# Sparse-attention decoder layer on eight cores: values placed one unit later in TensorE's static order

## What was changed

Only `plan()` changes, and with it the order in which TensorE meets values, scores and pieces. Before, values of any unit up to m could stand in the slot behind the scores of unit m when the cost model found room. Now only values of units up to m-2 can, whose exponential the scores of unit m have waited for already; values of unit m-1 or m are not put there, unless the ring of four buffers forces it (which takes a unit three behind). The condition `v_must` is computed ahead, and is itself the same.

```diff
             while True:
                 vk, vu = TILE[nv]
                 v_ready = 1e9
-                if nv <= m:
+                v_must = nv <= m and (m - nv >= NPT - 1)
+                if nv <= m - 2 or v_must:
                     v_ready = exp_end[nv]
                     if vu in (0, len(SEL[vk])) and nv:
                         v_ready = max(v_ready, osb_end[(vk, 0) if vu else (vk - 1, 1)])
-                v_must = nv <= m and (m - nv >= NPT - 1)
```

## What the kernel has to compute

```python
s_c = einsum('btgrd,bngd->bgrtn', q, k_cmp) * scale - slopes * d_c     # compressed blocks
p_c = where(ok_c, softmax(s_c), 0);  o_c = einsum(p_c, v_cmp)
imp = einsum('bgrtn,nj->bgtj', p_c, overlap)                           # importance of 256 blocks
top_val, top_idx = top_k(where(causal, imp + 1e4 * forced, -1), 16)
...
p_s = softmax(where(ok_s, q @ k_sel[top_idx] * scale - slopes * d_s, NEG_INF));  o_s = p_s @ v_sel[top_idx]
p_w = softmax(where(ok_w, q @ k_win * scale - slopes * d_w, NEG_INF));           o_w = p_w @ v_win
return g0 * o_c + g1 * o_s + g2 * o_w
```

## Baseline

| | |
|---|---|
| median of 3 runs | 2784.88 us (2777.37 to 2818.76) |
| profiled execution | 2778.99 us, span of the slowest core 2777.9 us |
| spans of the 8 cores | 2750.5 to 2777.9 us, granted clock 0.940 to 0.947 |
| TensorE busy | 2269.3 us (82%) |
| ScalarE busy | 1751.7 us (63%) |
| VectorE busy | 1152.5 us (41%) |
| GpSimd busy | 531.1 us (19%) |

### One profiled run, no edit

One profiled execution on the slowest core, in us unless ns is written; L12 is line 12 of the kernel. 1 busy time (PEld: TensorE's weight loads), 2 busy tenths in 40 slices (PEclk: granted clock), 3 DMA queues, 4 the chain that ended last, 5 costly groups with the idle time before them and its releaser, 6 DMA issues. The chain is left out here.

```text
span 2777.9 us, 59536 instructions; the slowest of 8 cores (2750.5 to 2777.9 us)
## 1 busy us (share of the span) xinstructions
PE 2269.3 (82%) x20232; PEld 1145.7 (41%) x20232; DVE 1152.5 (41%) x2491; ACT 1751.7 (63%) x2572; POOL 531.1 (19%) x442
## 2 busy tenths in 40 slices
PE   2697888887956788888887887888887779999999
PEld 1254444444423344444443444444443335444444
DVE  4454544555744212121221312322343445766676
ACT  0566655665535799999998898899887733112111
POOL 0112443432031001414213032130000011122110
PEclk8798888987978999999999999999999989999999
DMA  8999999993622102121102011110004043222202
GB/s 229 216 207 192 209 194 203 213 200 95 152 68 44 30 2 42 50 45 47 50 17 50 17 48 40 30 40 23 20 20 109 17 133 101 51 53 69 49 13 122
DMA packets 284471, 243.75 MB, mean 88 GB/s; under 512 B 208546, under 2 KB 241842, under 8 KB 283860
## 3 DMA queue, kind: packets, MB, share of 16 engines
q1 hardware_dynamic: 264660, 195.63, 30.9%
q0 software_dynamic: 19520, 44.31, 7.0%
HBM read 189.34 MB, written 25.45 MB: 77 GB/s over the span
## 5 line engine op out<-in xcount | busy, mean ns | idle before, releaser
L1915 ACT ACTIVATE PT<-bk 128x1024 bf16<-128x1024 f32 x1168 | 1147.4, 1026 | 208.1 <-PE bk L1772 169.6
L1772 PE MATMUL bk<-MQ,KTx 128*128 128x512 bf16 x2176 | 658.6, 383 | 16.2 <-DVE MQ L2084 9.5
L1794 PE MATMUL bk<-Vreg,PT 128*128 128x65 bf16 x8704 | 439.4, 193 | 179.4 <-ACT PT L1915 157.8
L1794 PEld LDWEIGHTS bk<-Vreg,PT 128*128 128x128 bf16 x8704 | 348.8, 97 | 506.4 <-issue 461.3
L2035 DVE TENSOR_SCALAR rsc<-bk 128x1 f32<-128x1 f32 x128 | 20.1, 157 | 732.1 <-PE bk L1818 722.0
L588 PE MATMUL bk<-Wkv,xT 128*128 128x512 bf16 (+1 forms) x1024 | 240.2, 387 | 102.2 <-DMA xT<-xn 87.4
L2286 ACT ACTIVATE rst<-bk 128x512 f32<-128x512 f32 x128 | 76.6, 598 | 351.2 <-PE bk L2235 321.3
L2250 PE MATMUL bk<-W2b,hid 128*128 128x512 bf16 x1024 | 222.3, 379 | 0.0
L698 ACT ACTIVATE xjunk<-Woutb 128x1024 bf16<-128x1024 f32 x128 | 135.6, 1060 | 109.3 <-DMA Woutb<-xr 97.9
L2364 DVE TENSOR_TENSOR KTx<-bk,KTx 128x512 f32<-128x512 f32 x256 | 175.9, 691 | 40.3 <-DVE KTx L2364 30.2
L588 PEld LDWEIGHTS bk<-Wkv,xT 128*128 128x128 bf16 x1024 | 107.4, 109 | 202.7 <-issue 139.0
(11 more groups left out here) (243 smaller groups left out, 2782.3 us busy)
## 6 DMA issues: line engine op xcount, KB each, us to landing
Woutb<-xr SPq DMA_DIRECT2D x128, 512.0 KB, 5.8
wld<-w_ada POOLq DMA_DIRECT2D x64, 256.0 KB, 2.9
Vreg<-w_ff SPq DMA_DIRECT2D x32, 512.0 KB, 3.6
KTx<-xr SPq DMA_DIRECT2D x16, 512.0 KB, 5.7
out<-KTx SPq DMA_DIRECT2D x16, 512.0 KB, 2.7
KTx<-w_ada SPq DMA_DIRECT2D x2, 2048.0 KB, 20.8
xt_scr<-xT SPq DMA_DIRECT2D x16, 256.0 KB, 5.7
KTx<-w_in POOLq DMA_DIRECT2D x16, 256.0 KB, 7.7
```

What stands on the lines that cost most here:

```text
L1772: mm = e.matmul(o, lhsT=lk, rhs=MQ[p][g][:, s_ // 16, :], start=True, stop=(mk is None))
L1794: mm = e.matmul(OB[g][:, r * 65:(r + 1) * 65], lhsT=PT[n % NPT][:, h * 128:(h + 1) * 128], rhs=rv, start=False, stop=(idx == nb - 1 and r ...
L1915: e.activation(out=PT[n % NPT][:], in_=SC[n % 2][:], func=AF.Exp).then_inc(a_e, 1)
```

## Forecast, written ahead of the run

ScalarE's exponentials were taken to pace attention; 1168 times 0.10 us gave about 120 us at most, less a quarter to a third, so about 85 us off 2785: forecast 2700 us, range 2665 to 2750.

## Measured

New time over old: 0.9661, so faster.

| | before | after |
|---|---|---|
| median | 2785.17 us (4 runs) | 2687.09 us (2684.91 to 2693.96, 4 runs) |
| ratio, 95% interval | | 0.9661 [0.9631, 0.9691] |
| span of the slowest core | 2777.9 us (core 3) | 2683.8 us (core 7) |
| TensorE, ScalarE busy | 2269.3, 1751.7 us | 2253.4, 1734.7 us |
| first to last exponential of the units, median of 8 cores | 1424.9 us | 1334.6 us |

The account below looks back on a forecast made before the run.

Parts of the forecast that it names:

- The loop: Attention: values ahead of scores awaiting the same exponential make two exponentials take 2.17 us; scores first gives 1.93 us.
- What bounds the stage: Attention: ScalarE's exponentials set the pace at 0.965 us each, so two need 1.93 us, just what the shortened loop takes.
- the ceiling: Attention: the most the change could gain, 1168 exponentials times 0.10 us, about 120 us.
- a sum of waits: Rival in the experiments, attention: each wait of values on an exponential has its own price, and prices add up; no chance given.
- The size: Whole kernel: about 85 us off, 2785 to 2700 us; faster by over 2% given 0.79.
- What stayed: Attention: a quarter to a third of the gain lost at tile starts, masked scores and slots packed before scores.
- The other side: Attention: values nearer the ring's end make 164 us of gaps, some 15 us at boundaries: 2850 us; slower by over 2%: 0.04.

## Review

### Why the prediction was right, and where one step was wrong

**The loop: the main cause.** The order on TensorE lets the scores of a unit wait for the exponential two units back. The prediction said that values placed in front of those scores, waiting for the same exponential, put their 0.24 us into a loop of two exponentials: 2.17 us instead of 1.93. This is the cause of the measured gain. Before, a clean stretch repeated every 2.155 us for two exponentials, with a gap of 0.21 us; after, every 1.91 us, without one. Over all units, scores start 1.41 us (median) after that exponential before the change and 1.17 us after it, and their own exponential 0.75 us later in both. With nothing but the values moved behind the next scores, and every other piece of work left in its slot, the kernel took 2688.7 us (ratio 0.9653), like the change (2687.1 us); with the values alone put back in the changed kernel it took 2810.1 us (1.0104), of which a part is another wait, for VectorE at the start of a branch.

**What bounds the stage: the step that was wrong.** The prediction said that ScalarE's exponentials set the pace, that two of them need 2 x 0.965 = 1.93 us, and that the shortened loop gives just that. They need less. In the pairs of the kernel before, the second exponential starts 1.94 - 1.02 = 0.92 us after the first, and next to an exponential of the compressed branch 0.90 to 0.92 us after it: 1.84 us for two at most. The 0.965 was a busy time divided by a number of exponentials, and a recorded duration (1.02 us) runs on while the next one could start. In the changed kernel the unbroken rows start alternately 0.92 and 0.99 us apart. Each exponential there starts 0.743 to 0.750 us after its scores, and those start 1.162 to 1.169 us after the exponential two back; the shortest of all units are 0.743 and 1.161 us. So the loop, at 1.91 us, still sets the pace, and every second exponential waits some 0.07 us that no idle time shows. That ScalarE is busy 196.0 of 200 us in such a stretch (183.1 before) doesn't mean that it is at its limit. The forecast did not suffer, because its 1.93 us was also about the length of the new loop: the size came out right by luck, and with 0.92 us for an exponential the ceiling would have been 1168 x 0.15 = 175 us instead of 120. On the slowest core 710 of the 1166 distances from one exponential to the next but one are now 1.90 to 1.925 us; 710 / 2 x 0.07 = 25 us is an estimate of what is left in the loop there. No run shortened it further.

The Trainium skill, "ScalarE: Activation LUTs", section "What ACT_TABLE_LOAD costs", gives 186 ns plus 0.833 ns for each element with immediate operands and an overlap of about 93 ns back to back; an estimate from it is 186 + 853 = 1039 ns for one and 946 ns back to back. The trace has 1.02 and 0.92 us, 2 to 3% less, with an overlap of 0.10 us. The 0.958 us of the unbroken row lies above both, as the loop's pace would.

**Why it is a loop and not a sum of waits.** Scores wait for the exponential two units back, so odd and even units are two chains that share ScalarE. With the values of every second unit moved, one chain keeps its values and holds the other: 2770.0 us, and the pattern of 2.155 us for two stayed. With about as many values moved in pairs, so that in each chain every second round is free, the gap came once in four exponentials (4.065 us for four, which is 2.155 + 1.91) and the kernel took 2747.0 us. The stage became 10 us shorter in the first case and 45 us in the second, half of the change's 90, with the same number of values out of the way: TensorE's own waiting is no measure of what a wait costs.

**The size.** The forecast was 85 us off, from a ceiling of 1168 x 0.10 = 120 us less a quarter to a third; measured were 98 us by the medians and 94 by the ratio. The account of the profiles: over attention, gaps under 0.35 us before exponentials fell from 392 to 63. Each is worth the difference of the two periods, 2.155 - 1.91 = 0.24 us, which is the values' 0.24: 329 x 0.24 = 79 us, of the 90 us by which the stage became shorter. The gaps of 0.35 to 2 us fell by 13 us in sum, and those of 2 us and more rose by 6 us.

**What stayed.** The prediction expected part of the gain to stay behind at tile starts, at masked scores, and at slots that the planner packs too full in front of scores. All three are in the trace of the changed kernel. Of the gaps of 0.15 to 0.7 us before the units' exponentials, 62 with 19.5 us have scores that started more than 0.1 us late, behind values or pieces, and 29 with 11.2 us have scores that started in time and are masked. What taking the full slots away would give is not shown: with slots closed 0.165 us sooner, the late ones fell to 28 with 11.8 us, the gaps over 0.7 us grew by 14 us, and the kernel took 2685.6 us, ratio 0.9664 against 0.9661. The larger part sits in few long gaps at tile boundaries: of ScalarE's idle time after the change, 111.4 us before the units' exponentials and 22.4 us before those of the compressed branch, gaps of 2 us and more hold 81.4 us, 67 of them in twelve gaps between 850 and 2200 us. In one of them TensorE, after scores, stands 4.21 us at the first compressed piece of the next tile until that tile's loads have landed (t1t is the last of them), with ready values behind it in its order, and ScalarE is idle for 5.05 us:

```profile
1892.42 0.59 PE L1772 MATMUL bk<-MQ,KTx 128*128 128x512 bf16 x2
1897.23 0.38 PE L1803 MATMUL bk<-MQ,KC 128*128 128x512 bf16 x1 [4.21 <-DMA t1t<-t]
1897.44 0.38 PE L1805 MATMUL bk<-CMr,identb 128*128 128x512 bf16 x1
1897.66 0.58 PE L1794 MATMUL bk<-Vreg,PT 128*128 128x65 bf16 x8
1898.05 1.04 PE L1772 MATMUL bk<-MQ,KTx 128*128 128x512 bf16 x2
```
```profile
1899.25 1.02 ACT L1915 ACTIVATE PT<-bk 128x1024 bf16<-128x1024 f32 x1 [5.05 <-PE bk L1772]
```

No run took such a wait away, so what it is worth is open.

**The other side.** The prediction's way to a slower kernel was that values one unit nearer to the end of the ring of four buffers would be forced and make new gaps. It hardly came: only 3.2 us of idle time before exponentials ended at values (L1794), against 2.0 before, and the gaps of 2 us and more grew from 75.1 to 81.4 us, where that way allowed some 15 us at boundaries. The Trainium skill, "Perfetto Trace Analysis", section "Optimization Strategy", says that the same gap repeating on the engine that should be saturated can mean too few buffers for the next tile. Here the repeating gap of 0.21 us went with the same two PSUM pairs and the same four buffers PT, by order alone. Whether a third PSUM pair would have hidden it too was not tried.

**Why the old plan had it.** The old rule let values in whenever the cost model saw room. It took the exponential as released 1.015 us after its start, and by its numbers values in front of scores fitted with 0.05 us to spare; the trace has them start 1.18 us after. With only that number corrected and the old rule kept, the planner put 112 instead of 985 values one unit behind, and the kernel took 2689.9 us in one execution.

### What to carry to other kernels

Where two engines feed each other through double buffers, write down the loop from one result to the next use of the same buffer, and keep out of it all work that isn't needed to close it: such work belongs behind the issue that the other engine waits for, not in front of it. Judge a static order by the period of the pacing engine in a clean stretch (here 2.155 us for two before and 1.91 after), not by its busy share: compare that period with the shortest distance at which the engine starts two such instructions anywhere in the trace (here 0.90 to 0.92 us each), since a share of 98% can still hide a wait in every second one. When two buffers make two chains, free both, since freeing one leaves the period as it was. A planner that fills slots to the last 0.05 us needs its release latencies from the trace, or a rule that doesn't depend on them.

### What the runs showed of the hardware

Back-to-back exponentials of 128x1024 overlap: each lasts 1.02 us, and the next can start 0.90 to 0.92 us after it (two in 1.94 us). In the unbroken rows of the changed kernel the distance is 0.958 us in the mean (24 in 23.05 us), alternately 0.92 and 0.99, since the loop with TensorE is longer than two exponentials; the recorded durations overlap even there, so this wait is in no idle time.

From the start of an exponential to that of a matmul that waits for it took 1.16 to 1.18 us, 0.14 to 0.16 more than its duration, and from the start of two 128x512 score matmuls to that of their exponential 0.74 to 0.75 us, 0.15 more than their 0.59 to 0.60 busy time. The loop without values, 1.17 + 0.74 = 1.91 us, is what was measured after the change; with the values' 0.24 us in it, it is the 2.155 us of before.
